# VectorE rounds the first chunk at three FFN boundaries, and the first step takes a fifth tile

## What was changed

At the boundaries into FFN 2, 3 and 4, ScalarE multiplies the first chunk of the projection's scaled output by the next gain ahead of time (`mgx`), and VectorE computes the rounded first chunk as `h * gain + mgx`, ahead of the addition that makes `h` itself. The first step of these FFNs takes a fifth output tile, the gates of tile 2. The matmuls of the residual's mean and the spread of its root move behind it.

```diff
+FIRST_BY_DVE = (1, 2, 4)
...
+        mgx = pad[:, 0, 0:L]
...
-                for step in ([tiles[0] + tiles[1]] if n else tiles[1:]):
+                gate = [(bank[ffn_banks(2, n)[0]][:, t0:L], u0 + 2, 0)]
+                for step in ([tiles[0] + tiles[1] + gate] if n else tiles[1:]):
                     for k in range(KC):
                         if k == 0 and n == 0:
                             pe.wait_ge(w_half, 2)
                         elif k == (0 if n else 4):
                             pe.wait_ge(w_ready, step[-1][1] + 1)
                         last = chunk([(dst, u, 2 * k + m) for dst, u, m in step], k, X_OF_FFN[n], t0)
                 for m in range(2):
-                    last[-2 + m].then_inc(gu_done, 1)
+                    last[(2 if n else 0) + m].then_inc(gu_done, 1)
...
-                    for part in range(2):
+                    for part in range(1 if n and f == f0 + 2 else 0, 2):
...
-                            if f == f0 + 2 and (part, k) == ((0, 2) if n else (0, 7)):
+                            if f == f0 + 2 and (part, k) == ((1, 0) if n else (0, 7)):
                                 mean_of_h(X_OF_FFN[n])
-                            if f == f0 + 2 and (part, k) == ((0, 6) if n else (1, 2)):
+                            if f == f0 + 2 and (part, k) == ((1, 4) if n else (1, 2)):
                                 spread_r(X_OF_FFN[n])
...
-                        for m in (2, 3):
+                        for m in (2, 3) if part else (3,):
...
-                                if (part, m, k) == (0, 3, 3):
+                                if (part, m, k) == (0, 3, 0):
                                     mean_of_h(X_OF_FFN[n])
-                                if (part, m, k) == (1, 2, 0):
+                                if (part, m, k) == (0, 3, 4):
                                     spread_r(X_OF_FFN[n])
...
                 for c in range(KC):
-                    x_high(n, c)
+                    if c or n - 1 not in FIRST_BY_DVE:
+                        x_high(n, c)
+                    else:
+                        act.wait_ge(h_ready, 8 * n + 1)
                     h_square(n, c)
+
+            def first_chunk_gained(pj):
+
+                g = GAIN(*PRE_GAIN[pj + 1], 0)
+                act.wait_ge(mg_ready, 8 * pj + 1)
+                act.activation(mgx[:, PROJ_T0[pj]:L], mg[:, 0, PROJ_T0[pj]:L], ACT.Copy, scale=vec_a[:, g:g + 1]).then_inc(mgx_ready, 1)
...
-                for c in range(KC):
+                def rounded(c):
+                    g = GAIN(*PRE_GAIN[n], c)
+                    dve.wait_ge(h_scaled, 8 * pj + c + 1)
+                    dve.wait_ge(mgx_ready, FIRST_BY_DVE.index(pj) + 1)
+                    dve.scalar_tensor_tensor(xh[:, c, t0:L], h[:, c, t0:L], vec_a[:, g:g + 1], mgx[:, t0:L],
+                                             ALU.mult, ALU.add).then_inc(xh_ready, 1)
+
+                first = 1 if pj in FIRST_BY_DVE else 0
+                if first:
+                    scale(0)
+                    rounded(0)
+                    add(0)
+                    dve.wait_ge(h_ready, 8 * n + 1)
+                    low_x(n, 0)
+                for c in range(first, KC):
                     scale(c)
                     add(c)
-                    if c >= 1:
+                    if c > first:
                         low_x(n, c - 1)
                 low_x(n, KC - 1)
                 if n == 5:
```

More of the change, by code:

```diff
@@ L300, in build @@
             "norm_q_sum", "norm_q_root", "norm_q_ready", "shift_ready", "rest_doubled"))
+        mgx_ready = sem("first_chunk_gained")
         s_vin, wh_half, w_half = (sem(n) for n in ("norm_gains_landed", "wh_half", "w_half"))
@@ L1162, in ffn @@
                     group(1, it)
+                if pj in FIRST_BY_DVE:
+                    first_chunk_gained(pj)
                 group(3)
@@ L1200, in projection @@
                         high(u0 + g + 4, 0)
+                    if g == 1 and pj in FIRST_BY_DVE:
+                        first_chunk_gained(pj)
                 root_of_projection(pj)
@@ L1395, in recurrent_out @@
                     act.activation(mg[:, m, t0:L], rout_dst(m), ACT.Copy, scale=vec_a[:, g:g + 1]).then_inc(mg_ready, 1)
+                    if m == 1:
+                        first_chunk_gained(4)
                     if m == 5:
```

## The program it belongs to

```python
def rms_norm(x, g):
    y = x * lax.rsqrt(jnp.mean(x * x, axis=-1, keepdims=True) + NORM_EPS)
    return y * g

def swiglu(x, w_in, w_out):
    h = x @ w_in
    return (jax.nn.silu(h[..., :D_FF]) * h[..., D_FF:]) @ w_out

for layer in range(DEPTH):
    g = norm_gains[layer]
    h = h + 0.5 * rms_norm(swiglu(rms_norm(h, g[0]), ffn_w_in[layer, 0], ffn_w_out[layer, 0]), g[1])
    hn = rms_norm(h, g[2])
    m = attention_mixer(hn, ...) if layer % 2 == 0 else recurrent_mixer(hn, ...)
    h = h + rms_norm(m, g[3])
    h = h + 0.5 * rms_norm(swiglu(rms_norm(h, g[4]), ffn_w_in[layer, 1], ffn_w_out[layer, 1]), g[5])
return h[:, N_META:]
```

## Where the time went without the edit

| | |
|---|---|
| time, median of 3 runs | 1056.71 us (1056.37 to 1057.62) |
| span of the profiled execution | 1056.4 us |
| TensorE (PE) busy | 1042.7 us, 99% |
| VectorE (DVE) busy | 699.6 us, 66% |
| ScalarE (ACT) busy | 556.1 us, 53% |
| GpSimd (POOL) busy | 82.2 us, 8% |
| longest wait of TensorE for VectorE's scaled tile (`tmp`, L1557), in FFN 4 | 1.6 us, once |

### One profiled run, no edit

The page is one execution under the profiler, slowest core; times in us unless marked ns, Lnnn a source line. Parts: engine busy times, 40 slices in busy tenths (PEclk is TensorE's granted clock), DMA queues, the critical chain, the costliest instruction groups (busy, mean ns, idle before and its releaser), DMA issues. The chain is left out here.

```text
span 1056.4 us, 20432 instructions
## 1 busy us (share of the span) xinstructions
PE 1042.7 (99%) x8314; PEld 1015.2 (96%) x8314; DVE 699.6 (66%) x1016; ACT 556.1 (53%) x814; POOL 82.2 (8%) x76
## 2 busy tenths in 40 slices
PE   9999999999999999999999999999999999999997
PEld 8999999999889999999999999999999999999986
DVE  6766655478868866665487666554888677676652
ACT  6554454467776544444455444444578764544641
POOL 0000000018004000003000000030024120000000
PEclk9999999999999999999999999999999999999999
DMA  9654446635105355435736445457246425646531
GB/s 308 209 183 159 153 146 195 224 119 171 43 1 160 121 190 189 158 111 190 234 124 199 160 159 162 144 188 227 78 142 217 160 83 184 214 159 227 182 129 40
DMA packets 161198, 170.14 MB, mean 161 GB/s; under 512 B 3312, under 2 KB 154152, under 8 KB 161128
## 3 DMA queue, kind: packets, MB, share of 16 engines
q1 hardware_dynamic: 160744, 168.70, 49.4%
q0 software_dynamic: 96, 0.28, 0.1%
q10 hardware_dynamic: 288, 0.18, 0.1%
HBM read 167.82 MB, written 1.05 MB: 160 GB/s over the span
## 5 line engine op out<-in xcount | busy, mean ns | idle before, releaser
L1461 DVE TENSOR_TENSOR wl<-raw,wh 128x2048 fp32r<-128x2048 f32 (+2 forms) x164 | 341.3, 2102 | 142.8 <-ACT wh L1022 142.5
L487 PE MATMUL bank<-xh,wl 128*128 128x272 f32 (+1 forms) x1492 | 431.8, 289 | 1.6 <-DVE tmp L1557 1.6
L489 PE MATMUL bank<-xh,wh 128*128 128x272 f32 (+1 forms) x1492 | 428.5, 287 | 0.0
L488 PE MATMUL bank<-xl,wh 128*128 128x272 f32 (+1 forms) x1492 | 427.0, 286 | 0.0
L1022 ACT ACTIVATE wh<-raw 128x2048 fp32r<-128x2048 f32 (+2 forms) x164 | 282.2, 1745 | 105.2 <-PE bank L489 82.0
L487 PEld LDWEIGHTS bank<-xh,wl 128*128 128x128 f32 x1492 | 281.1, 188 | 3.4 <-DVE tmp L1557 1.9
L489 PEld LDWEIGHTS bank<-xh,wh 128*128 128x128 f32 x1492 | 281.1, 188 | 0.0
L488 PEld LDWEIGHTS bank<-xl,wh 128*128 128x128 f32 x1492 | 281.0, 188 | 0.0
L488 PE MATMUL bank<-al,wh 128*128 128x272 f32 x528 | 152.2, 288 | 0.0
L487 PE MATMUL bank<-ah,wl 128*128 128x272 f32 x528 | 152.2, 288 | 0.0
L489 PE MATMUL bank<-ah,wh 128*128 128x272 f32 x528 | 151.4, 287 | 0.0
(11 more groups left out here) (208 smaller groups left out, 1165.4 us busy)
## 6 DMA issues: line engine op xcount, KB each, us to landing
raw<-in_ffn_w_in SPq DMA_DIRECT2D x87, 1024.0 KB, 5.3
raw<-in_ffn_w_out SPq DMA_DIRECT2D x24, 768.0 KB, 4.8
raw<-in_ffn_w_out SPq DMA_DIRECT2D x24, 640.0 KB, 4.3
raw<-in_ffn_w_out SPq DMA_DIRECT2D x10, 1024.0 KB, 5.1
raw<-in_rec_w_in SPq DMA_DIRECT2D x8, 1024.0 KB, 5.5
raw<-in_attn_w_qkv SPq DMA_DIRECT2D x6, 1024.0 KB, 5.2
raw<-in_attn_w_o SPq DMA_DIRECT2D x4, 1024.0 KB, 5.6
raw<-in_rec_gate_w SPq DMA_DIRECT2D x16, 256.0 KB, 5.0
```

Of the source, the lines that this page charges most:

```text
L487: pe.matmul(dst, b, mh, start=first, stop=False)
L488: pe.matmul(dst, a, ml, start=False, stop=False)
L489: return pe.matmul(dst, a, mh, start=False, stop=last)
L1461: dve.tensor_tensor(wl[:, slot(u), 0:kn * 256], w, wh[:, slot(u), 0:kn * 256].bitcast(F32), ALU.subtract).then_inc(w_ready, units)
```

## Expected

TensorE, busy 99% of the span, was taken to set the end, so only its hold-ups move the time: 1056.7 + 10.9 + 0.3 - 1.2 + 1.8 = 1068.5 us, range 1066.3 to 1070.3, with a 0.95 chance of slower.

## On the chip

Slower: a run takes 1.1% more time than it did.

The kernel with the change takes 1068.44 us (median of 4 runs, 1068.04 to 1070.11) against 1057.16 us (4 runs, 1056.37 to 1058.03) for the kernel before: ratio 1.011, 95% interval 1.0098 to 1.0122, 11.3 us slower. The timed values of one kernel scatter by about 2 us in every comparison here. Those of before, in 19 executions timed beside the experiments, lie in two groups, ten from 1056.0 to 1056.39 and nine from 1057.72 to 1058.55, so a median is read to about 1 us, and smaller things from the traces. A timed value is 1.7 to 1.8 us above the span of the same execution (1068.04 against 1066.3 in the kernel after); the profiled execution of before, with its span of 1056.4, therefore belongs to the upper group (about 1058.2, an estimate from that distance).

What follows compares the result with a forecast made beforehand.

Steps and rivals of the forecast that it cites:

- The stand: FFN 4's first chunk: TensorE waits for unit 2's split behind the residual, starting at 870.2 against 859.25, a loss of 10.9 us.
- The clock: After FFN 4's 11 us of standing, TensorE restarts at the 1.2 GHz level: 1.5 to 2 us lost, 1.8 summed.
- The shorter wait in FFN 4: FFN 4's spread comes 12 matmuls earlier, so most of the 1.6 us wait for a scaled tile goes: minus 1.2.
- The later mean in FFN 2 and 3: The spread comes 18 matmuls (2.25 us) later, just missing the second tile half: 0.2 us lost in each FFN.
- The earlier first chunk: Before FFN 4, VectorE has the chunk about 0.5 us earlier, but fillers stay: a boundary gains at most 0.1 us.
- strongest other side: At FFN 4 enough weight units are already split, nothing stands: 1055.7 us; chances 0.02 faster, 0.03 within 0.2%.
- these small terms: Boundary gains of at most 0.1 us and 0.2 us lost in each of FFN 2 and 3; 0.3 in the sum.
- the largest two terms: At FFN 4: 10.9 us of TensorE standing for unit 2's split, and 1.8 us for restarting at the lower clock.

## Looking back

### Why the prediction of a loss was right

**The main cause.** The fifth tile of FFN 4's first step uses weight unit 2, whose split VectorE issues only behind the residual and all low chunks. The step waits at its first chunk for the unit of its last tile, so TensorE stood for 11.2 us, although the weights of the four other tiles were split and the first chunk was rounded at its start. With the fifth tile taken out of FFN 4 alone the kernel took 1058.39 us (ratio to before 1.0007, interval 0.9997 to 1.0016); with that tile as the only change 1067.79 us (ratio 1.0103); with the whole change but the split issued ahead of the residual 1056.26 us (ratio 0.9996, interval 0.9986 to 1.0006). The whole change took 1068.44 us against 1057.16. The ratios of the three trial kernels are to 19 other executions of the kernel before, with a median of 1056.39 us.

**The stand, right.** The forecast read the split's place in the program and its end in the trace of before, and put the start of the step 10.9 us later. Counted from the start of the fillers it is 11.08 us later (13.36 against 2.28). The split itself ends 12.60 us behind the first scaled chunk, 12.08 before: 0.5 for VectorE's additional operation, where 0.4 had been put in.

**The clock.** The forecast took 1.5 to 2 us (1.8 in the sum) for the restart at the lower level. It rested on one row, which shows that the level falls where TensorE stands, and no row showed the size. With fillers running through the stand the granted clock stayed at 1.00 and the stretch from the first matmul to those of the residual's mean was 1.47 us shorter (14.52 against 15.99). With the fifth tile as the only change, the same restart cost 2.16. So the restart was rightly foreseen, and its size, 0.3 too large for this trace, differs from one trace to the next by 0.7. The Trainium skill, "TensorE: Matmul & The Clock Gate", section "What's actually happening", states that the clock has two levels, 1.2 GHz being the default that activity lifts, and that the point of return varies by ±500 ns because the monitor runs free and is not reset when a kernel starts. The traces agree on the levels: 0.50 in the standing stretch and behind it, 1.00 later. They vary by more than the page's figure: 3.3 us at the low level behind the restart in one trace and 4.9 in another.

**The shorter wait in FFN 4.** The forecast was minus 1.2 of the 1.6 us wait for a scaled tile, since the spread moves 12 matmuls ahead. Measured: a wait of 0.4 in place of 1.6. With FFN 4's four-tile step back, the 1.6 was back as well. Right.

**The later mean in FFN 2 and 3.** Forecast 0.2 each; the trace shows waits of 0.20 and 0.19 for the scaled tile, where the kernel before has none. Right.

**The earlier first chunk, a mis-sized term.** The forecast allowed at most 0.1 per boundary, because the filler matmuls end only when ScalarE's chunk is ready too. That took the recorded end of the fillers, 2.17 us behind their start, for the point at which the next matmul can start. The next one overlaps the last filler: behind the fillers' start the step begins after 1.93 us with VectorE's chunk, after 2.28 before, at the boundary into FFN 4 with four tiles. So 0.35 is gained at the start. Part of it is lost at the second chunk, for which TensorE waits 0.37 us with four tiles; VectorE now makes the rounded part and the rest of the first chunk ahead of it. From the fillers' start to the matmuls of the residual's mean, less the matmuls that now stand ahead of it, FFN 2 gains 0.19: 15.62 us before (334.04 to 349.66); 17.69 after (333.73 to 351.42) less 18 matmuls of 0.1255. FFN 3 gains 0.17 in the same way. With four tiles there is no gain: FFN 4 then takes 18.14 for 17.90. The wait behind the later mean takes the 0.2 back in FFN 2 and 3, so that the 0.3 us of loss that the sum had for these small terms came to nearly nothing.

**What is left where it works.** With the split ahead of the residual the early chunk and the fifth tiles bring nothing in FFN 2 and 3, and in FFN 4 the wait for a scaled tile falls from 1.6 to 0.3. The forecast's strongest other side was a kernel in which nothing stands, at 1055.7 us (its own terms add up to 1055.8), 0.9 under its 1056.7 for the kernel before. The median of 1056.26 against 1056.39, with an interval that reaches both sides of 1, neither shows nor excludes such a gain. Compared group by group, the times are about 0.9 us lower, which no interval shows. The traces support it: the span is 1053.4 us against 1056.4, and of these 3.0 us 1.67 belong to a stretch of the recurrent block that ran at the lower clock level only in the profiled execution of before, which leaves 1.3.

**The sum.** 10.9 + 0.3 + 1.8 - 1.2 was forecast, 11.8. The median of the change (1068.44) is 11.3 above that of before, and the profiled executions differ by 11.1 from the fillers' start to the end (199.4 and 210.5). Against these the forecast difference was 0.5 to 0.7 too large; against the 19 other executions of before (1056.39) the change is 12.0 slower. The forecast was added to 1056.7, and the median of before beside the change came out at 1057.16, 0.5 higher, which cancels the 0.5. Inside the sum the largest two terms were off by 0.2 and 0.3 in opposite directions. The mechanism was right; that the total came within 0.1 of the forecast 1068.5 is luck, since the times of one kernel scatter by 2 us.

### What to carry to other kernels

When a step is given a further operand, look up in the program of the producing engine where that operand is made, for every place where the step is used: three calls of one function looked alike here; in two the unit was split 2.8 and 0.6 us before the residual began, and in the third only behind the work that the step was meant to overlap. A single wait for the latest operand at the first chunk makes the whole step as late as that operand. Look for idle time of the producer ahead of the boundary: here moving one operation of 2.28 us into it took away the whole loss. Count the gain of an early start to the point where the engine is next held up, as half or more of it can be given back at the next chunk.

### What the runs showed that I had not expected

The length of the cold restart is not a constant of the kernel: 3.3 us at the lower level in one trace and 4.9 in another behind stands of nearly equal length (11.2 and 10.7 us), worth 1.47 and 2.16 us. The whole stretch at the lower level is about as long in both, some 10 us (862.1 to 872.4, and 864.3 to 874.5, worked out from the granted clocks of stretches), but in the second it lies later against the stand.

In the recurrent block, the same 32 gate matmuls take one of two times, whichever kernel runs. The timeline of TensorE in the kernel before, in the kernel after, and in the one with four tiles in FFN 4:

```profile
816.04 5.64 PE L920 MATMUL bank<-xc,raw 128*128 128x136 f32 x32 [2.07 <-ACT gr L1321]
```

```profile
816.31 3.97 PE L924 MATMUL bank<-xc,raw 128*128 128x136 f32 x32 [2.09 <-ACT gr L1338]
```

```profile
816.05 5.64 PE L924 MATMUL bank<-xc,raw 128*128 128x136 f32 x32 [2.07 <-ACT gr L1338]
```

Three of the six profiled executions show 5.64 (before, four tiles in FFN 4, the fifth tile alone), three 3.97 (after, the early split, the fillers), with the same code there in the kernel after and the one with four tiles. What differs is the clock. The busy time by stretch, for the kernel before and then for the kernel after:

```profile
817.00:818.00 1.00, 1.00 (x9) 1.00 (x8) 0.10 (x1) 0.59 (x2) 0.82 (x1) 0.71 0.00 0
818.00:819.00 1.00, 1.00 (x7) 1.00 (x6) 0.00 (x0) 0.21 (x1) 0.52 (x1) 0.50 0.00 0
819.00:820.00 1.00, 1.00 (x6) 1.00 (x6) 0.00 (x0) 0.27 (x1) 0.00 (x0) 0.50 0.00 0
820.00:821.00 1.00, 1.00 (x7) 1.00 (x7) 0.00 (x0) 0.40 (x1) 0.00 (x0) 0.58 0.00 0
```

```profile
817.00:818.00 1.00, 1.00 (x11) 1.00 (x10) 0.35 (x1) 0.83 (x2) 0.56 (x1) 1.00 0.00 0
818.00:819.00 1.00, 1.00 (x11) 1.00 (x10) 0.00 (x0) 0.52 (x2) 0.79 (x1) 1.00 0.00 0
```

In all six, TensorE stands for 2.07 to 2.09 us before these matmuls. In three the granted clock then falls to 0.50, in the kernel before from about 817.4 to 820.8, and in the other three it stays at 1.00. So a stand of 2.1 us came before a fall in some executions and not in others, and the fall cost 1.67 us. Why it falls in one execution and not in the next, these traces do not show.

This explains why the boundary into FFN 4 comes 1.0 to 1.6 us earlier in the three with 3.97, and it belongs to no part of the change. It goes with the two groups of times too: each of the three profiled executions with 5.64 belongs to the upper group of its kernel, and each with 3.97 to the lower. The mean granted clock of the whole execution says the same of the 19 of the kernel before: 0.999 or 1.000 in the lower group, 0.997 or 0.998 in the upper. The groups lie about 1.9 us apart, of which 1.67 are these matmuls. No run was made in which the stand alone was changed, so the cause of the groups is read from the records and not tested.
